# Rotation table by a three-term recurrence past 64 positions, with the state loop begun behind the first projection

**Profiler page.** How to read it: one execution, slowest core, us unless ns; L and a number is a source line. 1 busy time by engine, 2 the same in 40 slices (tenths; PEclk the granted TensorE clock), 3 DMA queues, 4 the chain that set the end, 5 groups by cost and what they waited for, 6 DMA issues and landing times.

```text
span 1523.6 us, 22861 instructions
## 1 busy us (share of the span) xinstructions
PE 1469.6 (96%) x7443; PEld 1187.9 (78%) x7443; DVE 1265.6 (83%) x1669; ACT 985.4 (65%) x1295; POOL 144.4 (9%) x191
## 2 busy tenths in 40 slices
PE   6998899999998889999999999999999999999998
PEld 5664466999998568888888888888888888888886
DVE  8988994666644898889888889888888888988997
ACT  6111353544432677787787787778778778778774
POOL 2177700000000120000000000000000000001000
PEclk9998797999999999999999999999999999999999
DMA  6601253555464479999999999999999999999993
GB/s 238 237 28 56 62 179 134 174 166 169 141 179 160 158 285 387 371 365 371 379 352 380 366 371 375 370 364 371 372 371 357 379 376 359 372 380 362 383 394 125
DMA packets 217376, 434.84 MB, mean 285 GB/s; under 512 B 10673, under 2 KB 56909, under 8 KB 217052
## 3 DMA queue, kind: packets, MB, share of 16 engines
q1 hardware_dynamic: 212854, 416.99, 76.3%
q0 software_dynamic: 3840, 13.62, 2.4%
q10 hardware_dynamic: 622, 3.45, 0.6%
HBM read 423.47 MB, written 11.03 MB: 285 GB/s over the span
## 4 chain that ended last, share of the span: by engine, by line
PE 85%; DVE 4%; issue 1%; ACT 1%; DVEq 0%
PE bank L1451 21%; PE bank L1455 20%; PE bank L1456 20%; PE bank L1278 3%; PE bank L1282 3%; PE bank L1281 3%; PE bank L1476 2%; PE bank L1293 2%; PE bank L1297 1%; PE bank L1296 1%; PE bank L970 1%; PE bank L1229 1%; PE bank L1245 1%; PE bank L1113 1%; PE bank L1248 1%
## 5 line engine op out<-in xcount | busy, mean ns | idle before, releaser
L2356 DVE TENSOR_TENSOR split<-raw_w,split 128x1024 fp32r<-128x1024 f32 x672 | 783.6, 1219 | 50.1 <-ACT split L1822 48.9
L1822 ACT ACTIVATE split<-raw_w 128x1024 fp32r<-128x1024 f32 x672 | 688.9, 1061 | 105.1 <-PE bank L1451 103.9
L1451 PE MATMUL bank<-split,xgr 128*128 128x512 f32 x896 | 359.2, 401 | 6.1 <-DVE split L2356 6.0
L1455 PE MATMUL bank<-split,xgr 128*128 128x512 f32 x896 | 354.3, 395 | 0.0
L1456 PE MATMUL bank<-split,xgr 128*128 128x512 f32 x896 | 354.2, 395 | 0.0
L1451 PEld LDWEIGHTS bank<-split,xgr 128*128 128x128 f32 x896 | 169.0, 189 | 44.2 <-DVE split L2356 6.4
L1456 PEld LDWEIGHTS bank<-split,xgr 128*128 128x128 f32 x896 | 168.9, 188 | 40.2
L1455 PEld LDWEIGHTS bank<-split,xgr 128*128 128x128 f32 x896 | 169.1, 189 | 37.9
L1451 PE MATMUL bank<-split,hbr 128*128 128x512 f32 x448 | 178.7, 399 | 0.0
L1455 PE MATMUL bank<-split,hbr 128*128 128x512 f32 x448 | 176.9, 395 | 0.0
L1456 PE MATMUL bank<-split,hbr 128*128 128x512 f32 x448 | 176.8, 395 | 0.0
(11 more groups left out here) (450 smaller groups left out, 1844.2 us busy)
## 6 DMA issues: line engine op xcount, KB each, us to landing
raw_w<-in_moe_gate SPq DMA_DIRECT2D x112, 1024.0 KB, 7.2
raw_w<-in_moe_up SPq DMA_DIRECT2D x112, 1024.0 KB, 7.8
raw_w<-in_moe_down SPq DMA_DIRECT2D x112, 1024.0 KB, 7.1
ring<-in_w_gate SPq DMA_DIRECT2D x11, 1024.0 KB, 5.5
ring<-in_w_up SPq DMA_DIRECT2D x11, 1024.0 KB, 8.0
ring<-in_w_down SPq DMA_DIRECT2D x8, 1408.0 KB, 7.7
ring<-in_w_in SPq DMA_DIRECT2D x5, 2048.0 KB, 10.9
ring<-in_w_out SPq DMA_DIRECT2D x2, 2048.0 KB, 8.3
```

Source lines behind the costliest of these rows:

```text
L1451: first = mm(out, hi, place[:, s, 0, cols], start=start, stop=False)
L1455: mm(out, lo, place[:, s, 0, cols], start=False, stop=False)
L1822: A(place[:, s, 0, :], raw_w[:, at:at + BLOCK], ACT.Copy).then_inc(sem("high_ready"), 1)
L2356: TT(place[:, s, 1, :], raw_w[:, at:at + BLOCK], place[:, s, 0, :].bitcast(F32), ALU.subtract).then_inc(sem("low_ready"), 1)
```

**Starting point.**

| what | value |
|---|---|
| timed runs | 1525.0, 1530.35, 1530.5 us, median 1530.35 |
| the profiled execution, its own time | 1525.81 us |
| its span, first to last instruction | 1523.6 us |
| mean granted TensorE clock | 0.974 of 2.4 GHz |
| PE, DVE, ACT, POOL busy over the span | 96%, 83%, 65%, 9% |
| the same from 58.4 to 158.7 us (state loop) | 85.8, 85.7, 16.4, 72.3 us of 100.3 |

**Reference program.**

```
z = h @ w_in
u, q, k, v, qi, ki, wi = jnp.split(z, SPLITS, axis=-1)
...
lam_bar = jnp.exp(lam * dt)
b_bar = ((lam_bar - 1.0) / lam)[..., None] * lax.complex(b_re.astype(f32), b_im.astype(f32))
bu = jnp.einsum('blgc,gpc->blgp', ug.astype(jnp.complex64), b_bar)
...
a_cum, h = lax.associative_scan(combine, (a, bu), axis=1)      # h_t = lam_bar h_{t-1} + bu_t
...
y = jnp.real(jnp.einsum('blgp,gcp->blgc', h, c_mat)) + d_skip * ug
```

**Patch.**

- The doubling stops at 64 positions (`STEPS_AT`). Past it, `table_steps(j0, count)` extends `count` tiles by a three-term recurrence: with b = m // 2, the rotation at position m + t is 2 cos(b angle) times the one at m + t - b, less the one at m + t - 2b. A step adds up to m // 2 positions: 32, 48, 72 and 56. It takes one operation for 2 cos, two multiplications and two subtractions instead of four and two.
- Tiles 0 to 7 are extended ahead of the loop, tiles 8 to 11 behind `state_tile(0)`, tiles 12 to 15 behind `state_tile(1)`.
- The loop's list begins behind u: tile 0 comes first, then qi, kw and the others are spread anew over the groups. ("y", 2) and "ke" go behind tile 15.
- `norm(0)` goes ahead of the last nine small operations that give `factors`.

```diff
-NORM_AT = 1
+STEPS_AT = 64
...
-    f = ["norm0", "gcol"] + four("u") + four("qi") + ["kw"]
+    f = ["norm0", "gcol"] + four("u")
...
-    groups = [[], four("qis") + ["kis", "wiT"], [("q", 0), "wbd"], [("q", 1)] + keys(0), [("q", 2)] + keys(1),
-              [("q", 3), "qn"], four("qs") + keys(2), [("k", 0)] + keys(3), [("k", 1)] + keys(4), [("k", 2)] + keys(5),
-              four("qe") + [("k", 3)], ["kn"] + keys(6, 7), ["kidT", ("y", 0)], four("ks"), [("y", 1), ("y", 2)],
-              four("ke")]
+    groups = [[], [("qi", 0), ("qi", 1)], [("qi", 2)], [("qi", 3), "kw"], four("qis") + ["kis", "wiT"], [("q", 0), "wbd"],
+              [("q", 1)] + keys(0), [("q", 2)] + keys(1), [("q", 3), "qn"] + keys(2), four("qs") + keys(3),
+              [("k", 0)] + keys(4), [("k", 1)] + keys(5), [("k", 2)] + keys(6), four("qe") + [("k", 3)],
+              ["kn"] + keys(7) + ["kidT", ("y", 0)], four("ks") + [("y", 1)]]
...
         f += group + [("bur", j), ("bui", j)]
+    f += [("y", 2)] + four("ke")
...
             link(nc.vector.reciprocal(s1, s1))
+            dve.wait_ge(sem("x_in"), 16)
+            norm(0, param("g_mix0"))
             link(TS(s2, lbr, -1.0, None, ALU.add))
...
+            def table_steps(j0, count):
+
+                js, m = slice(j0, j0 + count), STEPS_AT
+                while m < NP_:
+                    n = min(m // 2, NP_ - m)
+                    tmp = [etmp[:, k * 1024:k * 1024 + count * n].rearrange("p (j t) -> p j t", j=count) for k in range(2)]
+                    twice = ang[:, js].unsqueeze(2)
+                    link(TS(twice, er3[:, js, m // 2 - 1:m // 2], 2.0, None, ALU.mult))
+                    TT(tmp[0], er3[:, js, m - m // 2:m - m // 2 + n], twice.to_broadcast([P, count, n]), ALU.mult)
+                    link(TT(tmp[1], ei3[:, js, m - m // 2:m - m // 2 + n], twice.to_broadcast([P, count, n]), ALU.mult))
+                    for k, e in enumerate((er3, ei3)):
+                        last = TT(e[:, js, m:m + n], tmp[k], e[:, js, m - 2 * (m // 2):m - 2 * (m // 2) + n], ALU.subtract)
+                    link(last)
+                    m += n
+
+            table_steps(0, NJ // 2)
...
                 if kind == "bur":
                     state_tile(name[1])
+                    if name[1] < 2:
+                        table_steps(NJ // 2 + 4 * name[1], 4)
```

More of the change, by code:

```diff
@@ L1040, in _ @@
             HOME = {"qis": 0, "qs": 1, "ks": 0}
-            for name in FILLS[FILL_NO[("qi", 0)]:FILL_NO[LOOP_END]]:
+            for name in FILLS[FILL_NO[("bur", 0)]:FILL_NO[LOOP_END]]:
                 kind = name[0] if isinstance(name, tuple) else name
@@ L2011, in _ @@
             m = 1
[L2012 to L2031, removed]
+            while m < STEPS_AT:
+                tmp = [etmp[:, k * 1024:k * 1024 + NJ * m].rearrange("p (j t) -> p j t", j=NJ) for k in range(4)]
+                pr, pi = [e[:, :, m - 1:m].to_broadcast([P, NJ, m]) for e in (er3, ei3)]
+                TT(tmp[0], er3[:, :, 0:m], pr, ALU.mult)
+                TT(tmp[1], ei3[:, :, 0:m], pi, ALU.mult)
+                TT(tmp[2], er3[:, :, 0:m], pi, ALU.mult)
+                link(TT(tmp[3], ei3[:, :, 0:m], pr, ALU.mult))
+                TT(er3[:, :, m:2 * m], tmp[0], tmp[1], ALU.subtract)
+                link(TT(ei3[:, :, m:2 * m], tmp[2], tmp[3], ALU.add))
+                m *= 2
```

**Predicted.** Neither PE nor DVE was taken to bound the loop alone, each waiting in turn; the last tile's shift moves the total. Terms -1.0 + 6.2 + 0.15 - 1 = +4.3, say +4 us, gave 1532 us, range 1520 to 1541.

**After the run.** New time over old: 1.0050, so close to no change.

The changed kernel takes 1535.28 us (median of 17 runs, 1531.7 to 1540.9) against 1528.9 us (17 runs, 1525.0 to 1530.5) of the kernel before. The ratio is 1.0050, 95% interval 1.0037 to 1.0062. On two other chips the same program came out at 1.0072 (1.0057 to 1.0088) and 1.0079 (1.0057 to 1.0101). By the medians the change costs 6 to 11 us, where +4 was forecast.

A forecast was written before the change was run, and what follows sets the result against it.

The forecast's parts named there:

- rival A: The forecast itself for the whole kernel: +4 us, reaching from +1 to +7, chance 0.56.
- Rival C: PE's granted clock stays low after its 11 us pause in the loop: total past +8, +9 to +13, 1539 us, chance 0.18.
- Term 1: Table arithmetic on DVE: a third of the elements goes, three calls with small steps eat most of it, -1.0 us.
- Term 2: Quarters on DVE behind tiles 0 and 1: each of 12 POOL operations costs 0.45 to 0.6 us, +6.2 us.
- Rival B: The quarters meet little of POOL's work: -1 to -5 us, 1527 us, chance 0.14.
- Term 3: norm(0) ahead of nine small operations on DVE: it may wait for ACT's square root, +0.15 us.
- The banks: PE ahead of the second "qis": it stands still 11 us, until tile 2's scan frees a bank at 75.6 us.
- Term 4: DVE's waits ahead of tiles in the loop: 9 to 14 us against 11.8, -1 us (from -3 to +2).
- All behind it follows: After the loop: every microsecond by which the last tile moves was taken as a microsecond of the total.
- D: PE keeps up in the loop and DVE's waits fall near 0: -6.5 us, or -12.5 without POOL meetings; 1518 us, chance 0.12.

The follow-up runs named there:

- e2_table_alone: The kernel before with the recurrence for all 16 tiles ahead of the loop, old order and norm place; 1523.91 us, ratio 0.9974 to before.
- e4_pool_after: The changed kernel, but POOL begins on tiles 0 and 1 only when the quarter behind each is done; 1534.37 us, ratio 1.0045 to before.
- a2_changed_again: The changed kernel unaltered, run again on a second chip; 1538.81 us, ratio 1.0072 to the kernel before.
- a3_changed: The changed kernel unaltered, run again on a third chip; 1538.07 us, ratio 1.0079 to the kernel before.
- e1_all_ahead: The changed kernel with the recurrence for all 16 tiles ahead of the loop, no quarter in it; 1526.87 us, ratio 1.0001 to before.
- e6_order_alone: The kernel before, its old doubling table whole ahead of the loop, with the new fill order and norm place; 1534.09 us, ratio 1.0045 to before.
- e3_norm_back: The changed kernel with norm(0) and its wait back behind the nine small operations; 1535.20 us, ratio 1.0054 to the kernel before.
- e5_warm: The changed kernel with 21 idle matmuls in PE's pause ahead of the second "qis"; 1533.89 us, ratio 1.0046 to the kernel before.
- e7_two_ahead: The kernel before with the whole recurrence ahead of the loop, tiles 0 and 1 behind qi and ahead of kw; 1523.18 us, ratio 0.9966.
- e8_order_c: The kernel before with the whole recurrence ahead, tile 0 behind qi's third part, tile 1 behind its fourth, tile 2 behind kw; 1518.86 us, ratio 0.9946.
- e4b_pool_after: The changed kernel with POOL held on tiles 0 and 1 until each quarter is done, repeated on another chip; 1531.66 us, ratio 1.0028 to before.

**Why the prediction was right, and where a size was off.**

Forecast was +4 us; measured were +6.4 us by the medians of the first chip (ratio 1.0050) and 10 to 11 on the two others. Two forecast mechanisms are there in place and size: the quarters' meetings with POOL and PE's pause for tile 2's bank. The sum was too small. That the first chip came near +4 is partly luck: +10 and +11 lie outside rival A's +1 to +7, though the time itself is inside the range everywhere. (The range's end of 1541 is C's +13 on 1528; its "+10" would give 1538.)

- **Term 1, the table (-1.0).** Half table 11.9 us with its collision, 11.9 forecast; a quarter 9.5, 9.4 forecast. Right in size. What I failed to weigh is that the same arithmetic in one call is worth 6.5 us (e2_table_alone).
- **Term 2, collisions with POOL (+6.2).** (9.46 - 6.37) x 2 = 6.2 us on DVE, as forecast; of the medians it is 0.8 us on one chip and 6.4 on another. On DVE that is 0.51 us for each of the 12 POOL operations. The Trainium skill, page "SBUF — State Buffer", section "Who interferes with whom", calls the shared port pair an exclusive lock for which a DVE instruction with two SBUF inputs contends with a GpSimd one that reads SBUF. An estimate by it, with POOL's 0.77 us each time, is up to 9.2 us. The trace agrees that DVE is held, at two thirds of that price; POOL is hardly held, its six operations take 4.62 us against 4.48 in e4_pool_after. The same section counts `tensor_scalar` among the operations that can contend; the 128x4 one, 0.68 us against 0.17, agrees, and I had no term for it beside the big operations. Rival B falls.
- **Term 3, norm (+0.15).** The table's first operation begins 1.29 us later in the profile after, but 0.19 later in a2_changed_again and 0.20 earlier in a3_changed, so most of it is that execution's. What the term lacks is the third meeting with POOL: the levels up to 64 take 11.3 us in all three, where those of before took 12.4 with 2.1 of L789's collision in them, so 10.3. That is 1.0 us at no price in the sum. With the later start it makes the 7.5 us that DVE is behind at "qis", where terms 1 to 3 made 5.3.
- **The banks.** PE's pause was forecast at 11 us, ending at 75.6: it was 11.4, ending at 77.7, and 11.5 ending at 76.2 in a3_changed, released by tile 2's scan. Tile 8's wait was forecast at 5 us and was 5.13, but this hit is luck: the same 5.13 us stand ahead of tile 8 in e1_all_ahead and e6_order_alone, which have no pause there, so it belongs to the list and not to the pause.
- **Term 4, DVE's waits (-1), the step that was mis-sized.** They are 13.1 us in the profile after and 12.9 in a2_changed_again where 11.8 stood, +1.3 and +1.1 instead of -1; only in a3_changed are they 9.3, and there the last tile ends at 162.7 us, where 163 was forecast. Two things are in it. The list itself: with the whole table ahead of the loop, the last tile ends at 156.2 us in the new list (e1_all_ahead, which has the norm's new place too) and at 153.3 in the old one (e2_table_alone), 2.9 us lost by an order that I had at -1. And the low clock: I had allowed 1.8 us of it behind the pause; PE lost 5.7 there in the profile after, 1.9 (3.14 - 1.68 and 1.16 - 0.68) in a3_changed.
- **The clock later in the loop** counts as much as behind the pause. In e3_norm_back it was back at 78.7 us, 3 us after PE, and yet the last tile ends 91.7 us behind tile 2, against 90.5 in the profile after and 86.7 in a3_changed. Low stretches at 89 to 93, 116 to 120 and 136 to 144 us go with waits of 1.81 us ahead of tiles 7 and 12 and of 4.82 ahead of tile 13, where a3_changed has none, none and 3.17.
- **Rival C, slower.** Its mechanism is there, its numbers only in part. Its sign, much more than 10 us at 0.5 between 76 and 140 us, stands at some 16 us in the profile after and in a2_changed_again (mean clock 0.87), 8 in a3_changed (0.94); but before had 11 (0.91), with dips at 78 and 139 us that C's count left out. From 76 to 150 us the profile after has 3 us more at the low clock than before, not the 7 that C wanted. The long low stretch began at 161 us, where C had 139, behind a dip from 137 to 144. On the chips of a2_changed_again and a3_changed the medians are 11.3 and 10.2 us over before, which is C's size; e5_warm's 4.9 us suggest that up to half of this goes with the clock, but no profile shows where, since those two profiled executions are among the shortest of their chips.
- **"All behind it follows."** Not quite: from the last tile to the search it is 17.7 us against 16.7, since ("y", 2) and "ke" now stand behind tile 15 on DVE, 1.0 us; in e1_all_ahead, with the same list, 17.7. I had no term for it.
- **D, faster.** DVE's waits came nowhere near 0: they are 9.3 to 14.9 us in all kernels with the new lists. 5.13 us ahead of one tile of the q and k parts stand in every one, e7_two_ahead and e8_order_c too, and 2.8 to 4.8 us at a later one.

The parts by ratio times 1528 us: the recurrence in one call is worth -4.0 in the old list (e2) and -6.7 in the new one (e6 against e1); the new list costs +6.9 with the old table and +4.1 with the new one; the calls inside the loop cost +8 (e3 against e1, which differ in the norm's place too). So the loss has two shown parts of its own, the list and the calls in the loop, and the recurrence in one call is a gain that hides part of it. In the profiles of that last pair DVE has 5.5 us more of table (the 6.5 of one call less the 1 of three) and 6.2 of meetings up to tile 2, 11.7 together; tile 2 ends 10.9 us later and so does the last tile (167.1 against 156.2). The starting of the loop 6 us earlier (46.96 against 52.84) brought nothing at tile 2.

What stays open: why the clock returns 4 us after the pause in one execution and 12 in another of the same program; why e4_pool_after gained less on its chip than e4b_pool_after; and why the changed kernel loses 4 to 5 us more on two chips than on the first, where its 17 runs were taken. A table finished still later in the loop, where DVE waits for PE (5.13 us at tile 8), wasn't tried.

**What to carry to other kernels.**

A loop that is fed through a few banks in a fixed order can begin early only if its consumer then stays with it: here the start moved forward by 11 us and the consumer left for 19 us of table, with PE able to lead by seven fills. When an operation count is cut by a third, do it in the largest calls that there are; splitting it to start earlier brought 1 us in place of 6.5, and put two-input SBUF operations beside a POOL that was busy. After a producer is shortened, look what stood hidden behind it (here PE's order), and move that by just as much: this turned 4 us (e2_table_alone) into 9 (e8_order_c, on another chip).

**What was unexpected of the hardware.**

- Idle matmuls in an 11 us pause kept the granted clock at 1.00 through 65 to 76 us, where it was 0.50 without them, and the mean clock of six executions at 0.975 to 0.978 instead of 0.967 to 0.972.
- The spread of one program's executions goes with that mean: the changed kernel's 17 runs go from 1531.7 us at 0.975 to 1540.9 at 0.967, those of before (last chip) from 1524.3 at 0.975 to 1531.1 at 0.969, about 1.1 us for 0.001. A single profiled execution may lie 3 to 5 us off its median (1525.81 against 1528.9 before, 1540.31 against 1535.28 after). That the clock is the cause is suggested only by e5_warm, where the idle matmuls raised it and the median fell.
- An operation as small as 128x4 was held for 0.5 us by POOL, nearly as long as one of 128x1120 (1.92 against 1.32 us): the price did not go by DVE's size. In these rows it went by POOL's: beside POOL's 128x512, two of which take 3.11 us, the small one was held for 0.95 us (1.12 against 0.17).
